# A two-layer mixer network: the long convolution's columns projected first, and the gate tiles' first loads and splits moved

### Which function is being tuned?

```python
p = h @ w_in[l]
pc = hc @ (w_in[l][:, :ML_STATE_COLS] if last else w_in[l])

def _mlstm_branch(p, ...):
    qk = jax.nn.silu(_dwconv(p[..., :2 * ML_W], conv_w, conv_b))      # 3 taps
    ...
def _conv_branch(p, dw_w, dw_b, ln_g, ln_b):                          # CV_K = 31 taps
    z = p[..., :CV_W] * jax.nn.sigmoid(p[..., CV_W:])
    z = _dwconv(z, dw_w, dw_b)
    return jax.nn.silu(_layernorm(z, ln_g, ln_b))

for i, z in enumerate(branches):
    gate = jax.nn.sigmoid(p[..., GATE_OFF + i * D_MODEL:GATE_OFF + (i + 1) * D_MODEL])
    term = gate * (z @ w_branch[i])
    y = term if y is None else y + term
return y @ w_out
```

### What does the change do?

- In `project`, the convolution's columns come before the queries and keys. The Silu of queries and keys is issued after the stage's last bank is emptied, instead of after the next part (`late_finish`).
- Gate tiles live in a `GateRing`, laid out before `project`. In the second layer, `project` fetches the first two gate tiles and splits the first one (high half on ScalarE after the Silus, low half on VectorE after the convolutions). In the first layer the first tile is still fetched and split in `mixers`, its low half now by VectorE.
- The first eight gate half-tiles alternate between banks 6 and 7, and wait for the sigmoid of the one before the last, no longer of the last.

```diff
-            (0, 2 * MIX, True, (0, TALL), qk_in, (qk_conv, qk_silu)),
             (CV_OFF, 2 * MIX, True, (t0, TALL), cv_in, (cv_conv, None)),
+            (0, 2 * MIX, True, (0, TALL), qk_in, (qk_conv, qk_silu)),
...
+            if then:
+                then.fetch(sp, then_first, then_rest)
...
+            if then:
+                then.split_lo(dve, then_hi)
...
-                    if evacuates:
+                    if not late_finish:
                         finish_part(eng, n - 1)
                 if evacuates:
-                    finish_part(eng, len(parts) - 1)
+                    for n in range(0 if late_finish else len(parts) - 1, len(parts)):
+                        finish_part(eng, n)
+                    if then:
+                        then.split_hi(eng, then_first, then_hi)
...
+    def gate_bank(i):
+        return K.ps[6 + i % 2] if i < 8 else K.ps[6]
...
+        fetched = 2 if last_only else 0
+        first = 1 if last_only else 0
...
-                for n in range(n_w):
-                    pool.wait_ge(hi_ready, n + 1)
+                for n in range(1, n_w):
+                    pool.wait_ge(hi_ready, n + 1 - first)
...
-                    if i:
+                    bank = gate_bank(i)
+                    if i > 8:
                         pe.wait_ge(gate_done, i)
+                    elif i >= 2:
+                        pe.wait_ge(gate_done, i - 1)
...
-                split_hi(0)
+                if not first:
+                    split_hi(0)
                 act.wait_ge(gates_biased, 1)
...
+                if not first:
+                    dve.wait_ge(hi_ready, 1)
+                    dve.tensor_tensor(w_lo[:, held.slot(0), :, :], wt[:, held.slot(0), :, :], w_hi[:, 0, :, :].bitcast(F32), ALU.subtract).then_inc(first_lo, 1)
                 dve.wait_ge(ml_in, 32)
```

More of the change, by code:

```diff
@@ L126, in part_width, with project @@
     return columns if columns <= width else width // P * P
-def project(K, weights, k_tiles, acts, jobs, width=256, ring=3, engine="scalar", lo_on="gpsimd", extra=(), buffers=None, ahead=0, side=None, before_follow=None, early=()):
+def project(K, weights, k_tiles, acts, jobs, width=256, ring=3, engine="scalar", lo_on="gpsimd", extra=(), buffers=None, ahead=0, side=None, before_follow=None, early=(), late_finish=False, then=None):
     nc = K.nc
@@ L152, in project @@
     following = any(follows)
-    names = ["psum_ready", "psum_free", "step", "hi_ready", "lo_ready", "follow_step", "followed", "extra_in", "early_in"] + [f"weights{r}" for r in range(ring)] + list(side.names if side else ())
+    names = ["psum_ready", "psum_free", "step", "hi_ready", "lo_ready", "follow_step", "followed", "extra_in", "early_in", "then_first", "then_rest", "then_hi"] + [f"weights{r}" for r in range(ring)] + list(side.names if side else ())
     K.uid += 1
@@ L158, in project @@
         first = 1 if ahead and split else 0
-        block, ready, free, step, hi_ready, lo_ready, follow_step, followed, extra_in, early_in, *loaded = mem.enter_context(stage(K, *names))
+        block, ready, free, step, hi_ready, lo_ready, follow_step, followed, extra_in, early_in, then_first, then_rest, then_hi, *loaded = mem.enter_context(stage(K, *names))
         if side:
@@ L192, in _ @@
                 sp.wait_ge(extra_in, 16 * len(extra))
+            if then:
+                then.land(sp, then_first, then_rest)
         @block.tensor
@@ L697, with __init__, slot, tile @@
 BRANCHES = (3, 1, 2, 0)
-def mixers(K, l, hT, zTs, yT, shared, qk, vones, gates, osig, y, gm, ft, tiles, streams):
+class GateRing:
+    def __init__(self, K, l):
+        self.K, self.l = K, l
+        with K.nc.sbuf_tensor(f"gr_hole{l}", [P, 16384], F32):
+            with K.nc.sbuf_tensor(f"gr_w{l}", [P, 3, KD, 256], F32) as raw:
+                self.raw = raw
+            with K.nc.sbuf_tensor(f"gr_wlo{l}", [P, 3, KD, 256], F32R) as lo, K.nc.sbuf_tensor(f"gr_whi{l}", [P, 2, KD, 256], F32R) as hi:
+                self.lo, self.hi = lo, hi
+    def slot(self, n):
+        return (n + 1) % 3
+    def tile(self, n):
+        at = BR_OFF + BRANCHES[n // 4] * D + n % 4 * 256
+        return self.raw[:, self.slot(n), :, :], self.K.dram["w_in"][self.l][:, at:at + 256].rearrange("(k p) n -> p k n", p=P)
+    def ahead(self):
+        return Ahead([[self.tile(n)] for n in range(2)], self.hi[:, 0, :, :], self.lo[:, 1, :, :], self.raw[:, 1, :, :])
+def mixers(K, l, hT, zTs, yT, shared, qk, vones, gates, osig, y, gm, ft, tiles, streams, held):
     nc = K.nc
@@ L747, in sb @@
             return scope.enter_context(nc.sbuf_tensor(f"mx_{name}{l}", shape, dt))
[L748 to L752, removed]
+        wt, w_lo, w_hi = held.raw, held.lo, held.hi
+        fetched = 2 if last_only else 0
+        first = 1 if last_only else 0
         wb = sb("wb", [P, 2, 2, 256])
-        gate = sb("gate", [P, 9, tw])
+        gate = sb("gate", [P, 9, TALL])
         pick4 = sb("pick4", [4, 4, P])
@@ L774, in mixers @@
                  "gm_stat", "gm_root", "gm_normed", "gm_mixed", "gm_rows", "gm_back", "gm_out",
-                 "ft_timed", "ft_copied", "ft_done", "ft_out", "step"]
+                 "ft_timed", "ft_copied", "ft_done", "ft_out", "step", "first_lo"]
         with stage(K, *names) as \
@@ L782, in mixers @@
                  gm_stat, gm_root, gm_normed, gm_mixed, gm_rows, gm_back, gm_out,
-                 ft_timed, ft_copied, ft_done, ft_out, step):
+                 ft_timed, ft_copied, ft_done, ft_out, step, first_lo):
             w_in, wb_in = (w_in0, w_in1, w_in2), (wb_in0, wb_in1)
@@ L789, in fetch @@
                 def fetch(n):
+                    if n < fetched:
+                        return
                     if n >= ring:
                         sp.wait_ge(gate_psum, 2 * (n - ring) + 2)
-                    at = BR_OFF + BRANCHES[n // 4] * D + n % 4 * 256
-                    sp.dma_start(wt[:, n % ring, :, :], K.dram["w_in"][l][:, at:at + 256].rearrange("(k p) n -> p k n", p=P)).then_inc(w_in[n % ring], 16)
+                    dst, src = held.tile(n)
+                    sp.dma_start(dst, src).then_inc(w_in[n % ring], 16)
                 def fetch_branch(n):
@@ L837, in _ @@
             def _(pool):
-                for n in range(n_w):
-                    pool.wait_ge(hi_ready, n + 1)
-                    pool.tensor_tensor(w_lo[:, n % ring, :, :], wt[:, n % ring, :, :], w_hi[:, n % slots, :, :].bitcast(F32),
+                for n in range(1, n_w):
+                    pool.wait_ge(hi_ready, n + 1 - first)
+                    pool.tensor_tensor(w_lo[:, held.slot(n), :, :], wt[:, held.slot(n), :, :], w_hi[:, n % slots, :, :].bitcast(F32),
                                        ALU.subtract).then_inc(lo_ready, 1)
@@ L847, in project_gate @@
                     cols = slice(j * P, (j + 1) * P)
-                    if j == 0:
-                        pe.wait_ge(lo_ready, n + 1)
-                    if i:
+                    if j == 0 and n:
+                        pe.wait_ge(lo_ready, n)
+                    elif j == 0 and not first:
+                        pe.wait_ge(first_lo, 1)
+                    bank = gate_bank(i)
+                    if i > 8:
                         pe.wait_ge(gate_done, i)
+                    elif i >= 2:
+                        pe.wait_ge(gate_done, i - 1)
                     for k in range(KD):
-                        last = products_of(pe, K.ps[6][:, 0:tw], (w_hi[:, n % slots, k, cols], w_lo[:, n % ring, k, cols]),
+                        last = products_of(pe, bank[:, 0:tw], (w_hi[:, n % slots, k, cols], w_lo[:, held.slot(n), k, cols]),
                                            both(hT, rows, k, slice(t0, TALL)), k == 0, k == KD - 1)
@@ L871, in project_branch @@
                     bank = K.ps[7]
+                    if i == 0:
+                        pe.wait_ge(gate_done, 8)
                     if i <= 24:
@@ L1035, in split_hi @@
                 def split_hi(n):
-                    act.wait_ge(w_in[n % ring], 16 * (n // ring + 1))
+                    if n >= fetched:
+                        act.wait_ge(w_in[n % ring], 16 * (n // ring + (0 if n % ring < fetched else 1)))
                     if n >= slots:
                         act.wait_ge(gate_psum, 2 * (n - slots) + 2)
-                    act.activation(w_hi[:, n % slots, :, :], wt[:, n % ring, :, :], ACT.Copy).then_inc(hi_ready, 1)
+                    act.activation(w_hi[:, n % slots, :, :], wt[:, held.slot(n), :, :], ACT.Copy).then_inc(hi_ready, 1)
                 def copy_conv():
@@ L1119, in _ @@
                         act.wait_ge(termed, i - 8)
-                    act.activation(gate[:, i % 9, :], K.ps[6][:, 0:tw], ACT.Sigmoid).then_inc(gate_done, 1)
+                    act.activation(gate[:, i % 9, 0:tw], gate_bank(i)[:, 0:tw], ACT.Sigmoid).then_inc(gate_done, 1)
                 for j in range(2):
@@ L1200, in take_branch @@
                     if i < 8:
```

(17 more changed lines are left out.)

### Where does the old version spend its time?

One profiled execution on the slowest core, in us unless ns is written; L12 is line 12 of the kernel. 1 busy time (PEld: TensorE's weight loads), 2 busy tenths in 40 slices (PEclk: granted clock), 3 DMA queues, 4 the chain that ended last, 5 costly groups with the idle time before them and its releaser, 6 DMA issues. The chain is left out here.

```text
span 4611.2 us, 62478 instructions
## 1 busy us (share of the span) xinstructions
PE 4215.6 (91%) x25458; PEld 3636.1 (79%) x25458; DVE 2525.5 (55%) x5087; ACT 1666.7 (36%) x2099; POOL 505.7 (11%) x140
## 2 busy tenths in 40 slices
PE   5899989999999999999768899999998987898788
PEld 4877468888887888888668689998887877887687
DVE  3735359766651344444455478754666645553664
ACT  2333033333332322222234244544444433443453
POOL 1321024300000000000043163000000012000000
PEclk7999989999999999999889899999999988998899
DMA  5421123445558655555433345777886511555164
GB/s 210 163 93 57 71 84 124 137 159 177 175 179 318 235 198 200 186 198 193 141 110 125 137 158 173 252 276 249 278 288 223 165 45 42 156 165 163 55 182 139
DMA packets 453480, 769.75 MB, mean 167 GB/s; under 512 B 20389, under 2 KB 324742, under 8 KB 432938
## 3 DMA queue, kind: packets, MB, share of 16 engines
q1 hardware_dynamic: 452554, 763.65, 49.5%
q10 hardware_dynamic: 640, 2.11, 0.1%
HBM read 662.31 MB, written 103.38 MB: 166 GB/s over the span
## 5 line engine op out<-in xcount | busy, mean ns | idle before, releaser
L113 PE MATMUL bank<-hThi_l,pr_whi 128*128 128x512 f32 (+1 forms) x2304 | 789.7, 343 | 41.0 <-POOL pr_wlo L1537 17.2
L113 PE MATMUL bank<-hTlo_l,pr_whi 128*128 128x512 f32 (+1 forms) x2304 | 779.0, 338 | 0.0
L113 PE MATMUL bank<-hThi_l,pr_wlo 128*128 128x512 f32 (+1 forms) x2304 | 778.8, 338 | 0.0
L113 PE MATMUL bank<-pr_whi,pr_ahi 128*128 128x512 f32 x1536 | 599.9, 391 | 8.3 <-DVE pr_alo L1826 8.2
L1649 ACT ACTIVATE pr_whi<-pr_w 128x2048 fp32r<-128x2048 f32 x270 | 515.6, 1910 | 250.0 <-DMA pr_w<-peer_v_in 233.6
L113 PE MATMUL bank<-pr_wlo,pr_ahi 128*128 128x512 f32 x1536 | 598.9, 390 | 0.0
L113 PE MATMUL bank<-pr_whi,pr_alo 128*128 128x512 f32 x1536 | 598.7, 390 | 0.0
L113 PEld LDWEIGHTS bank<-hThi_l,pr_whi 128*128 128x128 f32 x2304 | 441.5, 192 | 91.5 <-POOL pr_wlo L1537 20.1
L113 PEld LDWEIGHTS bank<-hThi_l,pr_wlo 128*128 128x128 f32 x2304 | 441.4, 192 | 45.8
L113 PEld LDWEIGHTS bank<-hTlo_l,pr_whi 128*128 128x128 f32 x2304 | 442.0, 192 | 43.5
L1812 DVE TENSOR_TENSOR pr_a<-pr_gs,pr_g 128x1024 f32<-128x1024 f32 (+1 forms) x128 | 122.7, 959 | 483.4 <-DMA pr_g<-dense_weights 483.4
(11 more groups left out here) (540 smaller groups left out, 8311.5 us busy)
## 6 DMA issues: line engine op xcount, KB each, us to landing
pr_w<-peer_u_in SPq DMA_DIRECT2D x128, 1024.0 KB, 5.7
pr_w<-peer_v_in SPq DMA_DIRECT2D x128, 1024.0 KB, 5.0
dense_weights<-pr_buf SPq DMA_DIRECT2D x12, 4096.0 KB, 16.9
gu_w<-ffn_w_up_in SPq DMA_DIRECT2D x88, 512.0 KB, 4.8
mx_w<-w_in_in SPq DMA_DIRECT2D x32, 1024.0 KB, 5.3
expert_scores<-pr_s SPq DMA_DIRECT2D x64, 512.0 KB, 6.8
pr_gs<-expert_scores SPq DMA_DIRECT2D x64, 512.0 KB, 5.8
pr_g<-dense_weights SPq DMA_DIRECT2D x64, 512.0 KB, 7.1
```

What stands on the lines that cost most here:

```text
L113: ins = pe.matmul(psum, a, b, start=first and i == 0, stop=last and i == len(terms) - 1)
```

### How fast was the old version?

| | us |
|---|---|
| median of 3 executions | 4614.64 |
| the profiled execution, its own time / its span | 4612.96 / 4611.2 |
| TensorE matmuls, busy | 4215.6 (91%) |
| VectorE / ScalarE / GpSimd, busy | 2525.5 (55%) / 1666.7 (36%) / 505.7 (11%) |
| first layer: TensorE's first matmul of `project`, first of the gates | 74.5, 206.3 |
| second layer: TensorE's first matmul of `project` | 2313.3 |
| second layer: the 31-tap convolution's first instruction | 2351.8 |
| second layer: TensorE busy in 2313 to 2373 / 2373 to 2425 | 54.64 of 60 / 28.70 of 52 |
| second layer: granted clock in these two stretches | 0.95 / 0.77 |
| one load of a ScalarE function table | 1.28 |

### What was predicted before the run?

TensorE was taken to bound the kernel, idling some 21 us at the second layer's stage boundary. Terms of -16 + 2 - 3 + 1 = -16 us gave 4598.5 us, 4589 to 4607 in 8 of 10 cases.

### Did it help?

The edit hardly moved the run time (-0.28%).

The changed kernel takes 4602.37 us in the median of 8 executions (4600.69 to 4608.42), the kernel before 4615.81 us (4608.99 to 4623.42) in 8 beside it: 0.9972 of its time, with a 95% interval of 0.9961 to 0.9983. That is 13.4 us less. Two executions far outside the rest, one of the kernel before at 5460.48 us and one of the kernel with one bank at 19555.35, are in no ratio of this document.

A forecast was written before the change was run, and what follows sets the result against it.

The forecast's parts named there:

- The boundary: Second layer's stage boundary: the gates start at once when the stage ends, near 2398 instead of 2414, 16 us earlier.
- the two convolutions' taps: Second layer, VectorE: the two chains need 50 us, begun near 2325 and ended near 2375, query and key taps by about 2385.
- the way to end slower: Both layers: VectorE's chains delay queries' taps, Silus, splits and fetches queue behind; no boundary gain, about 4620 us; slower 0.03.
- The projection's end: Second layer: shorter waits between the short convolution parts' small splits and products empty the last bank near 2389, not 2392.5.
- The second gate tile: Second layer: still split inside the mixers, behind the bias and softplus, giving back about 2 us.
- The second bank: Second layer's gates: products run while ScalarE waits for the normalised convolution, 2 to 4 us gained, 3 in the sum.
- The first layer: Late Silus and table load cost 3.6 us, VectorE's low half returns 2.2, two banks at most 1: net loss about 1.

### Why was the prediction right, and where its sum was not?

The prediction was 4598.5 us, between 4589 and 4607: 16 us less than before, by an earlier start of the second layer's gates. Measured were 4602.37 us, 13.4 us less. The direction, the place and about the size were right. Three of the terms were not, and they partly cancel, so that the sum came as near as 3 us is in part luck.

**The main cause.** TensorE stood idle at two places of the second layer, and the change shortens both. At the stage boundary its wait fell from 21.8 to 11.2 us and the projection ended 4.0 us earlier, so the gates began 86.1 us after the projection's start instead of 100.6. In the first gates its waits for a sigmoid fell from 10.7 us to 1.5 in one trace and 4.3 in another. With the first half of the change alone (order, late Silus, prefetch; one bank) the stage after the gates was reached 9.1 us earlier than before; with the second bank alone 6.6 us earlier; with both 14.9 and 17.3 us earlier in two traces. So about three fifths of the gain come from the boundary and two fifths from the bank, as far as single traces tell, when two of the same kernel lie 2.3 us apart.

**The boundary: 16 us forecast, 14.5 and 14.2 measured.** The forecast took 50 us for the two convolutions' taps, as long as they had taken before, and so put the last query and key taps at about 2385. They took 61.4 us, and the last Silu had to wait for its taps until 2396.0. This is the step that failed: the duration of the chain was not its own. It cost little, since the chain has slack beside the rest of the projection: two of the four Silus waited, 1.17 and 1.40 us. Started early, it overlaps seven of GpSimd's low halves, where before it overlapped four, and each holds one VectorE instruction for about 4 us. With six of the seven made for only 16 of their 256 columns, the taps took 37.7 us. The collision is one that the Trainium skill states: "A DVE instruction with two SBUF inputs contends with a GpSimd instruction that reads SBUF" (SBUF — State Buffer, Who interferes with whom). The trace agrees for these taps, which have two such inputs: a tap lasts 0.48 us alone and up to 5.0 us beside a split. What the forecast named as the way to end slower, long chains that hold back the queries' taps, is what happened here, only at a small price: the Silus waited 2.6 us, and the fetches did not queue behind them, since the first gate tile's high half began without a wait.

**The projection's end: right in number, not in its reason.** The forecast had the last bank emptied 3.5 us earlier and gave the new order as the cause. It came 4.0 us earlier. But with the old order kept and the Silus late (the gate tiles' fetches were there too, behind those of the projection), it still came 3.5 us earlier, and TensorE's waits for low halves in the projection were 4.4 us instead of 6.5 (4.0 in the changed kernel). What that leaves as the cause is the late Silus, no longer between ScalarE's splits.

**Order and prefetch together.** With the order undone the gates began at 89.1, with the prefetch undone at 91.6, against 86.1 with both and 100.6 before. So neither carries the boundary alone: on top of the rest the order is worth 3 us and the prefetch 5.5, and the other 6 of the 14.5 us stay whichever of the two is undone. The late Silus were never undone, so how much of those 6 us is theirs stays open. The order gives little, since what the convolution gains by an early start it loses in part to the splits it now meets: projected late, its last 30 taps ran free in 15.6 us.

**The second gate tile: 2 us given back, as forecast.** TensorE waited 2.8 and 2.6 us in two traces for its low half, whose high half stands behind the softplus on ScalarE. This also takes half of what the prefetch gives: undoing it cost 5.5 us at the first gate and 2 to 3 us at the last.

**The second bank: 3 us forecast, 7 to 9 measured.** This is the mis-sized term, and the largest error. The forecast saw the one wait for the sigmoid behind the normalised convolution, and put the gain at 2 to 4 us. That wait alone was 7.9 us before; all waits for sigmoids were 10.7 us, and the early start of the gates would have added another of 5.4 us for the first sigmoid, which with one bank did appear. With two banks 1.5 us were left in one trace, beside 3.5 us of a new wait for VectorE's rows, and 4.3 us in the other without it. Undone in the changed kernel, the bank cost 7.9 to 8.8 us at the last sigmoid; put alone into the kernel before, it brought 7.1.

Behind the 7.9 us the collision seems to stand again. In the kernel before, the Silu of the normalised convolution waited 6.55 us for VectorE, and VectorE was itself held: a 4x512 tensor_scalar took 4.81 us instead of 0.41 and a pair of tensor_tensors 5.09 instead of 0.76, each beside a GpSimd low half of a gate tile. That these two holds make the wait is read from the timeline alone and not shown by a run.

**The first layer: 1 us lost, as forecast in sign.** The late Silus and their table load take 3.5 us behind the last bank, which itself was empty 0.8 and 0.4 us earlier in the two traces; VectorE's low half, 2.29 us instead of the 4.5 that GpSimd takes, returns 2.2. The gates began at 132.2 and 132.7 instead of 131.8. The second layer then began 1.6 and 1.9 us later than before, counted from the first layer's projection, but that stretch scatters by 4.6 us among the five traces with this order in the first layer (one of them with one bank).

**The sum.** In the second layer -14.9 and -17.3 us in two traces, against -17 forecast; in the first some +2, against +1. That gives -13 to -15, and the medians -13.4. The second layer's terms cancelled: the boundary brought less, the bank more. The rest of the program behind that norm took 1970.0 us before and 1975.0 and 1971.9 in the two traces of the changed kernel; over all eight traces it scatters from 1970 to 1980 with no order by kernel, so the agreement within 1 or 2 us says nothing more.

### What carries over to other kernels?

A chain's measured duration holds only for the company it ran in. Before moving it, count which instructions of the engine that blocks it will now fall beside it, and price it as its shortest instructions plus nearly the whole blocking instruction for each (here 32.9 us plus 7 times 4, of blocks of 4.6 to 5.0). Then ask whether the chain ends last: here 11 us more of it cost 2.6.

A wait for a bank that one engine's in-order program empties is priced by what stands ahead of the emptying in that program, not by the emptying itself. Here a sigmoid of 0.4 us held TensorE for 8 us, and a second bank for eight products was worth nearly three quarters as much (6.6 against 9.1 us) as reordering and prefetching a whole stage boundary.

An earlier start only counts as far as the next thing that did not move: 5.5 us at the first gate were 2 to 3 at the last, because the second tile's split stayed where it was.

### What did the runs show of the hardware?

The block is one-sided in these traces. In the second layer of the changed kernel GpSimd's low halves of 128x2048 took 4.58 to 4.84 us beside VectorE's taps and 4.50 to 4.61 alone (up to 5.15 beside the first layer's longer taps), while a tap beside them grew from 0.48 to as much as 5.0 us. So the short instructions pay nearly the whole price. A tensor_scalar of 128x256 with one f32 input was held as well, 4.59 us instead of 0.41. For that form the Trainium skill (SBUF — State Buffer, Who interferes with whom) names another reason, that it can enter a mode that uses both ports; the trace shows the hold, not the mode.
